# Wide products of a split-precision block: the 512-column and the 256-column product of each weight tile issued side by side

## The chip, the cores and the metric

The kernel runs on one core of a Trainium2 chip as one program. The metric is device time in microseconds of that core; the time before is 1039.65 us, the median of three runs (1038.55 to 1040.07). Durations and order of instructions come from one profiled execution, whose time from the first to the last instruction is 1037.0 us.

## The reference

The reference is two transformer-like blocks for 256 tokens of width 1024 in float32. The first has a sparse attention branch, a gated recurrence (HGRN2) and a short convolution, mixed by gates; the second has two layers, each with two kinds of attention. Three times the output goes through a squared-ReLU MLP with an inner width of 4096. The parts that matter here are the products of the normalised tokens with weights:

```python
h = _rmsnorm(x, ln_mix_g[l])
proj = h @ w_in[l]
...
h = _rmsnorm(x, ln_mlp_g[l])
x = x + jnp.square(jax.nn.relu(h @ w_mlp_up[l])) @ w_mlp_down[l]
...
def squared_relu_mlp(h, w_up, w_down):
    return jnp.square(jax.nn.relu(h @ w_up)) @ w_down
```

## The kernel before

All weights stream through the core once, in 339 units of 128 x 1024 floats (512 KB), in the order in which they are used. SyncE loads a unit into one of four slots of `raw`. A float32 product is made of three products in the fp32r type: a value is split into a high part, which is the value rounded by a copy to fp32r, and a low part, the difference. ScalarE writes the high part of a unit into one of eight slots of `whi` (line 1183, semaphore `hi_done`), VectorE subtracts it and writes `wlo` (line 1658, semaphore `lo_done`). TensorE then forms high x high, high x low and low x high into one PSUM tile, and its last matmul of a unit raises `used`, which frees the slot for a later unit.

The activations are split in the same way. For the normalised tokens `hTw` holds, for each of the eight blocks of 128 features (`kt`, 0 to 7), 512 columns: 256 tokens' high part and, next to it, the 256 tokens' low part; `hT[0]` is the first half.

Most products call `three` (lines 441 to 445), three matmuls for one `kt`. The up projections of the three MLPs and five input jobs (`WIDE`: cc, ch, cb, fq, fk) are wide: with the weight tile as the stationary operand, one matmul of 512 columns gives high x high and high x low side by side in one PSUM bank, and one of 256 columns adds low x high onto the first half of that bank. ScalarE copies the second half out once the unit is done (lines 1431 and 1212), VectorE adds it to the first (line 2083). For one unit the eight 512-column matmuls, one for each `kt`, stand in a row, and then the eight 256-column ones:

```python
pe.wait_ge(sem("hi_done"), r * 16 + (u + k + 1))
for kt in range(KT):
    pe.matmul(o, whi[:, slot, kt * P:(kt + 1) * P], hTw[:, kt, :], start=kt == 0, stop=False)
pe.wait_ge(sem("lo_done"), r * 16 + (u + k + 1))
for kt in range(KT):
    m = pe.matmul(o[:, 0:S], wlo[:, slot, kt * P:(kt + 1) * P], hT[0][:, kt, :],
                  start=False, stop=kt == KT - 1)
m.then_inc(sem("used"), 1)
```

This form stands in four places: `unit` for the input jobs (lines 483 to 490), `up` for the MLPs (lines 875 to 882), and two functions for the first units behind a norm, `first_units` (lines 528 to 548) and `up_first` (lines 840 to 858). Those two take three units at a time, the first four `kt` of each before the last four of each, because the second half of the normalised tokens is ready later; so their runs are four long. An MLP goes up(0), up(1), down(0), and then up(g), down(g-1) in turn, a group being four units up and four units down; down uses `three` with 512 columns. The order of TensorE's instructions is the order of the program text; each engine runs its own list, and semaphores alone join them.

Of the kernel before, what the change touches and what calls it, by code (L numbers as in the profile page):

```python
# [20 lines left out]
P = 128  # L21
S = 256
TT = S // P
D = 1024
KT = D // P
UNIT = 1024
RAW = 4
RING = 8
# [93 lines left out]
def model(nc, stream, const, small, pos, relb, rb2, gfin, x_in, scratch, decay, out):  # L122
    with ExitStack() as ctx:
# [5 lines left out]
        def sem(name):  # L129
            if name not in sems:  # L130
                sems[name] = ctx.enter_context(nc.semaphore(name))
            return sems[name]
# [3 lines left out]
        whi = sb("whi", [P, RING, UNIT], F32R)  # L136
        wlo = sb("wlo", [P, RING, UNIT], F32R)

        x = sb("x", [P, TT, D])
        hTw = sb("hT", [P, KT, 2 * S], F32R)  # L140
        hT = [hTw[:, :, 0:S], hTw[:, :, S:2 * S]]
# [167 lines left out]
        pair_of, c = {}, 0  # L309
# [130 lines left out]
        def _(pe):  # L440
# [11 lines left out]
            for n in order:  # L452
                k = JOBS[n]["kind"]
# [21 lines left out]
            def unit(name, k, X, mid=None):  # L475

                j = JOBS[name]
                u = j["u0"] + k
                if name in WIDE:
                    if k % 2 == 0:  # L480
                        j["bank"] = pair_free((name, k // 2))
                    o = ps[:, j["bank"] + k % 2, :]
                    pe.wait_ge(sem("hi_done"), u + 1)
                    for kt in range(KT):
                        pe.matmul(o, whi[:, u % RING, kt * P:(kt + 1) * P], hTw[:, kt, :], start=kt == 0, stop=False)  # L485
                    pe.wait_ge(sem("lo_done"), u + 1)
                    for kt in range(KT):
                        m = pe.matmul(o[:, 0:S], wlo[:, u % RING, kt * P:(kt + 1) * P], hT[0][:, kt, :], start=False,  # L488
                                      stop=kt == KT - 1)
                    m.then_inc(sem("used"), 1)  # L490
                    if mid is not None:
                        mid()
                    return
                if k == 0:
                    j["bank"] = pair_free(name)
                pe.wait_ge(sem("lo_done"), u + 1)
                b = j["bank"]
                if j["kind"] == "F":
                    o = ps[:, b + k // 2, (k % 2) * S:(k % 2 + 1) * S]
                    for kt in range(KT):  # L500
                        if mid is not None and kt == KT // 2:
                            mid()
                        m = three(o, wsl(u, kt * P, (kt + 1) * P), X(kt), kt == 0, kt == KT - 1)
                else:
                    w = j["cols"]
                    kts = range(k * j["kpu"], min((k + 1) * j["kpu"], j["nkt"]))
                    for t in range(TT):
                        for kt in kts:
                            c = (kt - kts[0]) * w
                            m = three(ps[:, b + t, 0:w], X(kt, t), wsl(u, c, c + w), kt == 0, kt == j["nkt"] - 1)  # L510
                        if name in ("wo0", "wo1") and k == j["n"] - 1 and t == 0:
                            m.then_inc(sem("acc"), 1)
                        if mid is not None and t == 0:
                            mid()
                m.then_inc(sem("used"), 1)

            def first_units(i, jobs):

                outs = []
                for name, k in jobs:  # L520
                    j = JOBS[name]
                    wide = name in WIDE
                    if k == 0:
                        j["bank"] = pair_free((name, 0) if wide else name)
                    o = ps[:, j["bank"] + k, :] if wide else ps[:, j["bank"] + k // 2, (k % 2) * S:(k % 2 + 1) * S]
                    outs.append((j["u0"] + k, o, k % 2 == 0 or wide, wide))
                for kts in (range(0, KT // 2), range(KT // 2, KT)):
                    for no, (u, o, opens, wide) in enumerate(outs):
                        if kts.start == 0 and no == 1:
                            turn_x(2 * i, 1)  # L530
                        pe.wait_ge(sem("lo_done"), u + 1)
                        for kt in kts:
                            if no == 0 and kt % 2 == 0:

                                pe.wait_ge(sem("n_lo"), 8 * i + kt // 2 + 1)
                            a, b = wsl(u, kt * P, (kt + 1) * P), h_all(kt)
                            if wide:
                                pe.matmul(o, a[0], hTw[:, kt, :], start=kt == 0, stop=False)
                            else:
                                pe.matmul(o, a[0], b[0], start=opens and kt == 0, stop=kt == KT - 1, skip_group_check=True)  # L540
                                pe.matmul(o, a[0], b[1], start=False, stop=kt == KT - 1, skip_group_check=True)  # L541
                                m = pe.matmul(o, a[1], b[0], start=False, stop=kt == KT - 1, skip_group_check=True)  # L542
                        if wide:
                            for kt in kts:
                                m = pe.matmul(o[:, 0:S], wlo[:, u % RING, kt * P:(kt + 1) * P], hT[0][:, kt, :],
                                              start=False, stop=kt == KT - 1)
                        if kts.start:
                            m.then_inc(sem("used"), 1)

# [284 lines left out]
            def mlp(i):  # L834
                base = JOBS[f"mlp{i}"]["u0"]

                def up_first(u):

                    b = [pair_free((f"mlp{i}", 0))]
                    for kts in (range(0, KT // 2), range(KT // 2, KT)):  # L840
                        for k in range(3):
                            if kts.start == 0 and k == 1:
                                turn_x(2 * i + 1, 1)
                            if kts.start == 0 and k == 2:
                                b.append(pair_free((f"mlp{i}", 1)))
                            o, slot = ps[:, b[k // 2] + k % 2, :], (u + k) % RING
                            pe.wait_ge(sem("hi_done"), u + k + 1)
                            for kt in kts:
                                if k == 0 and kt % 2 == 0:

                                    pe.wait_ge(sem("n_lo"), 4 * (2 * i + 1) + kt // 2 + 1)
                                pe.matmul(o, whi[:, slot, kt * P:(kt + 1) * P], hTw[:, kt, :], start=kt == 0, stop=False)  # L852
                            pe.wait_ge(sem("lo_done"), u + k + 1)
                            for kt in kts:
                                m = pe.matmul(o[:, 0:S], wlo[:, slot, kt * P:(kt + 1) * P], hT[0][:, kt, :],  # L855
                                              start=False, stop=kt == KT - 1)
                            if kts.start:
                                m.then_inc(sem("used"), 1)
                    return b[1]

                def up(g, u, r=0):

                    if g == 0:
                        b = up_first(u)
                    for k in range(3 if g == 0 else 0, 4):
                        half = 2 * g + k // 2
                        if half < 2:
                            if k % 2 == 0:
                                b = pair_free((f"mlp{i}", half))
                        elif k % 2 == 0:  # L870

                            pe.wait_ge(sem("m_sum"), r * 4 + (HALVES * i + half - 1))
                            b = 2 * ((pair_of[f"mlp{i}"] + half) % 2)
                        o, slot = ps[:, b + k % 2, :], (u + k) % RING
                        pe.wait_ge(sem("hi_done"), r * 16 + (u + k + 1))
                        for kt in range(KT):
                            pe.matmul(o, whi[:, slot, kt * P:(kt + 1) * P], hTw[:, kt, :], start=kt == 0, stop=False)  # L877
                        pe.wait_ge(sem("lo_done"), r * 16 + (u + k + 1))
                        for kt in range(KT):
                            m = pe.matmul(o[:, 0:S], wlo[:, slot, kt * P:(kt + 1) * P], hT[0][:, kt, :],  # L880
                                          start=False, stop=kt == KT - 1)
                        m.then_inc(sem("used"), 1)

                def down(g, u, r=0):
# [227 lines left out]
            for u, (name, k) in enumerate(seq):  # L1112
# [32 lines left out]
                if u in (16, 18):  # L1145
                    c = 0 if u == 16 else 1
# [1369 lines left out]
```

## Time and profile before

| what | value |
|---|---|
| median of three runs | 1039.65 us (1038.55 to 1040.07) |
| profiled execution, first to last instruction | 1037.0 us |
| TensorE matmul busy | 1028.1 us, 99%, 5808 matmuls |
| TensorE weight loads busy | 877.7 us, 85%, 5808 loads |
| VectorE busy | 720.1 us, 69% |
| ScalarE busy | 581.3 us, 56% |
| mean granted TensorE clock | 0.998 |
| bytes read from HBM | 183.14 MB, 178 GB/s over the span |

Busy time is the time in which at least one instruction of an engine is in flight. Matmuls overlap: a 512-column one is shown with some 390 ns, while the next starts sooner than that. What a matmul costs in a stream is therefore the distance between two starts, which a timeline shows, and not its mean duration. PE stands for matmuls and PEld for the weight loads ahead of them; L877 is line 877 of the program.

### The profile page before, as it was taken

What the parts mean: (1) busy time and instruction counts of PE and PEld (TensorE: products, weight loads), DVE (VectorE), ACT (ScalarE), POOL (GpSimd) and SP (SyncE); (2) the same over time, 40 slices, a digit from 0 to 9 for tenths busy, and PEclk for the clock granted to TensorE, in tenths of its full rate; (3) what the DMA queues carried; (4) which work ended last, traced back from release to release, by engine and by line L of the source; (5) the groups of instructions that cost most, each with busy time, mean ns of one, the idle gap of its engine ahead of it and who ended that gap; (6) DMA issues with size and microseconds to landing.
All of it is one profiled execution on the core that took longest, in us unless ns stands there. A gap on an engine that the chain in (4) does not pass through costs nothing.

```text
span 1037.0 us, 16297 instructions
## 1 busy us (share of the span) xinstructions
PE 1028.1 (99%) x5808; PEld 877.7 (85%) x5808; DVE 720.1 (69%) x1156; ACT 581.3 (56%) x871; POOL 1.0 (0%) x8
## 2 busy tenths in 40 slices
PE   9999999999999999999999999999999999999997
PEld 7998788788888888888878888888998878888886
DVE  6898669687866565578776756666678669565663
ACT  6646575664654444464666545444569757444542
POOL 0000000000000000000000000000000000000000
PEclk9999999999999999999999999999999999999999
DMA  8855445455565656547424755656355336665541
GB/s 282 288 182 169 143 142 192 154 187 178 184 206 188 194 195 227 176 139 254 144 76 140 247 187 183 201 185 197 121 189 164 121 122 210 205 206 190 183 142 40
DMA packets 53846, 184.96 MB, mean 178 GB/s; under 512 B 6000, under 2 KB 9504, under 8 KB 53792
## 3 DMA queue, kind: packets, MB, share of 16 engines
q1 hardware_dynamic: 52736, 183.17, 54.1%
q10 hardware_dynamic: 1056, 1.06, 0.3%
q8 instruction: 35, 0.57, 0.2%
q14 instruction: 19, 0.16, 0.0%
HBM read 183.14 MB, written 1.07 MB: 178 GB/s over the span
## 4 chain that ended last, share of the span: by engine, by line
PE 98%; DVE 1%; DMA 0%; ACT 0%; issue 0%; SPq 0%; ACTq 0%; DVEq 0%
PE ps L443 19%; PE ps L444 19%; PE ps L445 19%; PE ps L877 15%; PE ps L880 8%; PE ps L485 3%; PE ps L561 3%; PE ps L649 2%; PE ps L488 2%; PE ps L852 2%; PE ps L673 1%; PE ps L855 1%; DMA x<-x_in 0%; PE ps L542 0%; PE ps L541 0%; PE ps L540 0%
## 5 line engine op out<-in xcount | busy, mean ns | idle before, releaser
L1658 DVE TENSOR_TENSOR wlo<-raw,whi 128x1024 fp32r<-128x1024 f32 x338 | 409.9, 1222 | 157.5 <-ACT whi L1183 154.3
L1183 ACT ACTIVATE whi<-raw 128x1024 fp32r<-128x1024 f32 x338 | 353.3, 1057 | 176.6 <-PE ps L445 120.8
L443 PE MATMUL ps<-whi,y_hi 128*128 128x512 f32 (+1 forms) x524 | 206.3, 394 | 0.0
L444 PE MATMUL ps<-wlo,y_hi 128*128 128x512 f32 (+1 forms) x524 | 203.6, 389 | 0.0
L445 PE MATMUL ps<-whi,y_lo 128*128 128x512 f32 (+1 forms) x524 | 203.5, 388 | 0.0
L877 PE MATMUL ps<-hT,whi 128*128 128x512 f32 x696 | 173.8, 392 | 0.0
L877 PEld LDWEIGHTS ps<-hT,whi 128*128 128x128 f32 x696 | 126.3, 189 | 23.4
L445 PEld LDWEIGHTS ps<-whi,y_lo 128*128 128x128 f32 x524 | 98.4, 188 | 20.6
L443 PEld LDWEIGHTS ps<-whi,y_hi 128*128 128x128 f32 x524 | 98.5, 188 | 19.2 <-issue 0.5
L444 PEld LDWEIGHTS ps<-wlo,y_hi 128*128 128x128 f32 x524 | 98.6, 188 | 18.5
L880 PEld LDWEIGHTS ps<-hT,wlo 128*128 128x128 f32 x696 | 94.9, 190 | 6.8
L880 PE MATMUL ps<-hT,wlo 128*128 128x256 f32 x696 | 97.0, 282 | 0.0
L443 PE MATMUL ps<-whi,hT 128*128 128x512 f32 (+3 forms) x248 | 94.2, 380 | 0.1
L445 PE MATMUL ps<-whi,hT 128*128 128x512 f32 (+3 forms) x248 | 92.6, 373 | 0.0
L444 PE MATMUL ps<-wlo,hT 128*128 128x512 f32 (+3 forms) x248 | 92.5, 373 | 0.0
L1431 ACT ACTIVATE arena<-ps 128x512 f32<-128x512 f32 x48 | 28.6, 595 | 67.8 <-PE ps L880 67.7
L2083 DVE TENSOR_TENSOR arena<-ps,arena 128x512 f32<-128x512 f32 x48 | 33.1, 690 | 43.2 <-ACT arena L1431 43.2
L443 PE MATMUL ps<-hT,whi 128*128 128x256 f32 x192 | 55.4, 288 | 0.0
L443 PEld LDWEIGHTS ps<-whi,hT 128*128 128x128 f32 x248 | 46.6, 188 | 9.2 <-DVE wlo L1821 0.8
L444 PE MATMUL ps<-hT,whi 128*128 128x256 f32 x192 | 54.3, 283 | 0.0
L445 PE MATMUL ps<-hT,wlo 128*128 128x256 f32 x192 | 54.3, 283 | 0.0
L445 PEld LDWEIGHTS ps<-whi,hT 128*128 128x128 f32 x248 | 46.6, 188 | 8.0
(274 smaller groups left out, 1143.7 us busy)
## 6 DMA issues: line engine op xcount, KB each, us to landing
raw<-stream SPq DMA_DIRECT2D x338, 512.0 KB, 4.0
x<-x_in SPq DMA_DIRECT2D x2, 512.0 KB, 4.2
arena<-scratch ACTq DMA_DIRECT2D x1, 1024.0 KB, 10.6
arena<-rb SPq DMA_DIRECT2D x1, 1024.0 KB, 6.3
bm<-decay SPq DMA_DIRECT2D x1, 1024.0 KB, 6.3
out<-arena SPq DMA_DIRECT2D x2, 320.0 KB, 2.2
cst<-const SPq DMA_DIRECT2D x1, 520.0 KB, 7.8
raw<-stream SPq DMA_DIRECT2D x2, 256.0 KB, 5.3
```

What stands on the lines that cost most here:

```text
L443: pe.matmul(o, a[0], b[0], start=start, stop=False)
L444: pe.matmul(o, a[0], b[1], start=False, stop=False)
L445: return pe.matmul(o, a[1], b[0], start=False, stop=stop)
L485: pe.matmul(o, whi[:, u % RING, kt * P:(kt + 1) * P], hTw[:, kt, :], start=kt == 0, stop=False)
L488: m = pe.matmul(o[:, 0:S], wlo[:, u % RING, kt * P:(kt + 1) * P], hT[0][:, kt, :], start=False, stop=kt == KT - 1)
L561: return pe.transpose(o, i, cst[0:n, C_ID:C_ID + n])
L877: pe.matmul(o, whi[:, slot, kt * P:(kt + 1) * P], hTw[:, kt, :], start=kt == 0, stop=False)
L880: m = pe.matmul(o[:, 0:S], wlo[:, slot, kt * P:(kt + 1) * P], hT[0][:, kt, :], start=False, stop=kt == KT - 1)
L1183: act.activation(whi[:, u % RING, :], raw[:, u % RAW, :], ACT.Copy).then_inc(sem("hi_done"), 1)
L1431: act.activation(crossed[:, half % 2, :, :], ps[:, b:b + 2, S:2 * S], ACT.Copy).then_inc(sem("m_cross"), 1)
L1658: dve.tensor_tensor(wlo[:, u % RING, :], raw[:, u % RAW, :], whi[:, u % RING, :].bitcast(F32), ALU.subtract).then_inc(sem("lo_done"), 1)
L2083: dve.tensor_tensor(v, ps[:, b:b + 2, 0:S], crossed[:, half % 2, :, :], ALU.add).then_inc(sem("m_sum"), 1)
```

## The change

A new function `both` issues the 512-column and the 256-column matmul of one `kt` one behind the other, and the four places call it in one loop over `kt`. The wait for the low part of the unit now stands ahead of the loop; the wait for the high part is left out, as the low part is made from it. In `first_units`, which waited for the low part already, the second loop is dropped.

```diff
@@ unit
-                    pe.wait_ge(sem("hi_done"), u + 1)
-                    for kt in range(KT):
-                        pe.matmul(o, whi[:, u % RING, kt * P:(kt + 1) * P], hTw[:, kt, :], start=kt == 0, stop=False)
                     pe.wait_ge(sem("lo_done"), u + 1)
                     for kt in range(KT):
-                        m = pe.matmul(o[:, 0:S], wlo[:, u % RING, kt * P:(kt + 1) * P], hT[0][:, kt, :], start=False,
-                                      stop=kt == KT - 1)
+                        m = both(o, u % RING, kt)
                     m.then_inc(sem("used"), 1)
...
+            def both(o, slot, kt):
+
+                c = slice(kt * P, (kt + 1) * P)
+                pe.matmul(o, whi[:, slot, c], hTw[:, kt, :], start=kt == 0, stop=False)
+                return pe.matmul(o[:, 0:S], wlo[:, slot, c], hT[0][:, kt, :], start=False, stop=kt == KT - 1)
...
@@ first_units
                             if wide:
-                                pe.matmul(o, a[0], hTw[:, kt, :], start=kt == 0, stop=False)
+                                m = both(o, u % RING, kt)
...
-                        if wide:
-                            for kt in kts:
-                                m = pe.matmul(o[:, 0:S], wlo[:, u % RING, kt * P:(kt + 1) * P], hT[0][:, kt, :],
-                                              start=False, stop=kt == KT - 1)
...
@@ up_first
-                            pe.wait_ge(sem("hi_done"), u + k + 1)
+                            pe.wait_ge(sem("lo_done"), u + k + 1)
                             for kt in kts:
...
-                                pe.matmul(o, whi[:, slot, kt * P:(kt + 1) * P], hTw[:, kt, :], start=kt == 0, stop=False)
-                            pe.wait_ge(sem("lo_done"), u + k + 1)
-                            for kt in kts:
-                                m = pe.matmul(o[:, 0:S], wlo[:, slot, kt * P:(kt + 1) * P], hT[0][:, kt, :],
-                                              start=False, stop=kt == KT - 1)
+                                m = both(o, slot, kt)
...
@@ up
-                        pe.wait_ge(sem("hi_done"), r * 16 + (u + k + 1))
-                        for kt in range(KT):
-                            pe.matmul(o, whi[:, slot, kt * P:(kt + 1) * P], hTw[:, kt, :], start=kt == 0, stop=False)
                         pe.wait_ge(sem("lo_done"), r * 16 + (u + k + 1))
                         for kt in range(KT):
-                            m = pe.matmul(o[:, 0:S], wlo[:, slot, kt * P:(kt + 1) * P], hT[0][:, kt, :],
-                                          start=False, stop=kt == KT - 1)
+                            m = both(o, slot, kt)
```

## Rows read from the trace of the kernel before

**Rows 1.** The page: busy time by engine, granted clock in 40 slices, chain by engine.

```profile
PE 1028.1 (99%) x5808; PEld 877.7 (85%) x5808; DVE 720.1 (69%) x1156; ACT 581.3 (56%) x871; POOL 1.0 (0%) x8
...
PEclk9999999999999999999999999999999999999999
...
PE 98%; DVE 1%; DMA 0%; ACT 0%; issue 0%; SPq 0%; ACTq 0%; DVEq 0%
```

**Rows 2.** Waits: engine line <- releaser: us in total, times, longest us.

```profile
ACT whi L1183 <- PE ps L445: 120.8, 74, 3.0
...
PE ps L561 <- ACT arena L1294: 1.2, 1, 1.2
...
PE ps L699 <- POOL arena L1637: 1.0, 1, 1.0
```

**Rows 3.** Matmul groups by line and form: count | busy us, mean ns | idle before.

```profile
L877 PE MATMUL ps<-hT,whi 128*128 128x512 f32 x696 | 173.8, 392 | 0.0
L880 PE MATMUL ps<-hT,wlo 128*128 128x256 f32 x696 | 97.0, 282 | 0.0
...
L485 PE MATMUL ps<-hT,whi 128*128 128x512 f32 x144 | 36.8, 397 | 0.0
...
L852 PE MATMUL ps<-hT,whi 128*128 128x512 f32 x72 | 19.8, 396 | 0.0
...
L538 PE MATMUL ps<-hT,whi 128*128 128x512 f32 x16 | 4.4, 398 | 0.0
```

**Rows 4.** Timelines of VectorE at 450 and TensorE at 460: start, length in us.

```profile
450.43 2.37 DVE L1658 TENSOR_TENSOR wlo<-raw,whi 128x1024 fp32r<-128x1024 f32 x2 [0.27 <-ACT whi L1183]
...
460.60 2.00 PE L485 MATMUL ps<-hT,whi 128*128 128x512 f32 x8
```

**Rows 5.** Chain of work in order of time, 273 to 312: start, length, piece.

```profile
276.44 1.84 PE ps L877 x8
...
284.81 1.84 PE ps L877 x8
...
298.51 1.81 PE ps L877 x8
300.33 0.95 PE ps L880 x8
301.28 1.84 PE ps L877 x8
```

**Rows 6.** TensorE's timeline, a down group behind an up unit, 48 starts of 512 columns.

```profile
287.44 0.40 PE L443 MATMUL ps<-whi,y_hi 128*128 128x512 f32 x1
287.68 0.40 PE L444 MATMUL ps<-wlo,y_hi 128*128 128x512 f32 x1
...
288.60 0.39 PE L445 MATMUL ps<-whi,y_lo 128*128 128x512 f32 x1
...
298.12 0.39 PE L445 MATMUL ps<-whi,y_lo 128*128 128x512 f32 x1
```

**Rows 7.** TensorE's timeline, a run of 256 columns; 20 starts from the first row.

```profile
509.62 0.28 PE L444 MATMUL ps<-hT,whi 128*128 128x256 f32 x1
...
511.90 0.28 PE L445 MATMUL ps<-hT,wlo 128*128 128x256 f32 x1
```

**Rows 8.** Weight loads by line and form, 500 to 502.5, such a run.

```profile
L444 PEld LDWEIGHTS ps<-hT,whi 128*128 128x128 f32 x7 | 1.3, 191 | 0.0
```

**Rows 9.** TensorE's timeline, the units split into runs of four.

```profile
446.13 1.08 PE L538 MATMUL ps<-hT,whi 128*128 128x512 f32 x4
...
447.52 0.28 PE L540 MATMUL ps<-hT,whi 128*128 128x256 f32 x1
...
857.93 1.09 PE L852 MATMUL ps<-hT,whi 128*128 128x512 f32 x4
...
862.14 0.63 PE L877 MATMUL ps<-hT,whi 128*128 128x512 f32 x2
```

## The prediction

> **What bounds the kernel now.** The first view to read is the page's busy times and the chain that ended last [rows 1]. TensorE is busy for 1028.1 of 1037.0 us, 98% of the chain is matmuls, and its clock row is at the top digit in all 40 slices. A busy TensorE is not yet a TensorE at its peak, so the second view is TensorE's own list of waits [rows 2]: two waits, 1.2 and 1.0 us, neither on a weight tile. The kernel is one stream of matmuls, issued back to back, and its time is the sum of the distances from each matmul's start to the next one's. The other engines can only matter if they come late, and [rows 2] show them waiting for TensorE (ScalarE's copies of weights to whi waited 120.8 us for a slot that a matmul frees).
>
> The groups by line and form [rows 3] say how much of the stream the change touches: 696 + 144 + 72 + 16 = 928 products of 512 columns and 928 of 256, so 928 pairs in 116 tiles (weight units) of eight pairs. 105 of these units run 8 + 8, and 11 (lines 852/855 and 538/545) run 4 + 4 + 4 + 4. The mean durations there (392 and 282 ns) overlap their neighbours and are no price; the price is the distance from start to start, which the timelines give.
>
> **The change part by part.**
>
> *What is removed and added.* No matmul, weight load, column, DMA or vector instruction is added or removed. Each unit loses one wait (hi_done; the 4 + 4 units, where they had it, likewise), and the wait for the low part moves ahead of the unit's first 512-column product, some 1.8 us earlier: that is how long the 512-column piece lasts [rows 5]. What else changes is the order of 16 matmuls with their 16 weight loads inside one unit, in one PSUM bank.
>
> *The earlier wait: nothing.* Behind it stands the whole matmul stream, so a late low part would cost its lateness in full. I matched the n-th write of wlo with the n-th unit over the trace, for all wide units but the two of the mixed first blocks: the shortest lead is 8.9 us. That unit's low part is the first of the two writes that start at 450.43 and last 2.37 us together, so it ends near 451.7, and its matmuls start at 460.60 [rows 4]. 1.8 us out of 8.9 leave 7.1 us of cover; if that cover were gone, each microsecond of lateness would cost one per unit. The waits that remain (the bank pair, the chunks of the normalised x) stay where they were. DMA and the splits of weights are released by the unit's last matmul, as before, so nothing in them moves but by the length of a unit.
>
> *The order: the whole question.* Three prices come from long, even stretches. A run of 512-column products takes 288.60 to 298.12 for 42 steps, 226.7 ns each [rows 6]. A run of 256-column products takes 509.62 to 511.90 for 19 steps, 120.0 ns each [rows 7]. So a pair at these even prices costs 346.7 ns, and eight cost 2.774 us. A unit now costs more: 276.44 to 284.81 in the chain is three units in 8.37 us, 2.79 each, when the unit ahead ended in 256-column products; and 298.51 to 301.28, 2.77 us, when 512-column products stood ahead [rows 5]. The difference lies at the switches. The first five steps of 512 columns after a run of 256 take 287.44 to 288.60, 1.16 us, or 232 ns each, 27 ns above five even ones [rows 6]; this is also 1.84 against 1.81 for the piece of eight [rows 5]. The other way round, the switch gives a little back: the piece of eight 256-column products after 512s reads 0.95 us, and 7 x 0.120 of it leave 0.110 for the first; the unit of 2.77 us less 8 x 0.2267 and 7 x 0.120 leaves 0.116 [rows 5]. I take 113 ns between them, 7 under the even price.
>
> The base: of the 87 units of lines 877/880, 18 follow a down group (six ups a layer, three layers), so the mean is (69 x 2.79 + 18 x 2.77) / 87 = 2.786 us; 105 units make 292.5 us. The 11 split units run blocks of 4 + 4 in 1.40 us (857.93 to 862.14 is three blocks, 4.21 us, 350.8 ns a pair) [rows 9], 30.9 us. Together 323.4 us of the span.
>
> After the change a unit is sixteen switches. The even price, 346.7 x 928 = 321.7 us, is the value I take, 1.7 us less than the base. The reason is that in an alternation a first 512-column step after a 256 is followed at once by a first 256-column step after a 512, and the two surcharges have opposite signs; the rest of the 27 ns is spread over the second to fifth product of a 512 run, which no longer exist. A weight load's mean is 191 ns, but in a 256 run the loads follow each other at 120 ns with no idle time between them [rows 7, 8], so if the load is what sets 120 there, a 256 followed by any load still costs 120, and a 512 covers its load in full: the same sum.
>
> The bounds of a pair, from the nearest rows. Below: both steps at their short form, 226.7 + 113 = 339.7 ns, 315.2 us, a gain of 8.2. Above: both at their long form, 232 + 120 = 352 ns, 326.7 us, a loss of 3.3; the very first step after a 256 run reads 0.24 us (287.44 to 287.68, to the nearest 10 ns), and with that alone repeated a pair would be 360 ns and the loss 10.7. No run of 512 or 256 in the rows falls under the lower end, so a larger gain is excluded as far as they go. The value is nearest to the rows of even runs because these hold for hundreds of products; the rows of short runs [rows 9] pull it up: 350.8 ns where the kind changes every four, but 446.13 to 447.52, 1.39 us or 347.5 ns a pair, in another such block.
>
> *A rule of the Trainium skill against the change.* The rows show steps that depend on what ran before, 226.7 or 232 ns for the same 512 columns [rows 6]. The page "TensorE: Matmul & The Clock Gate" of the Trainium skill, section "Back-to-back issue gap", gives the warm gap by the columns alone, N/2.4 + 2.5 ns; as an estimate from that page a pair would be 325 ns in either order and the change worth nothing. The even rows (226.7 and 120.0) disagree with its figures, and the switches disagree with its independence of order. The same page's section on what each phase is for lets the next weights load while the present matmul runs, with a read port of its own; that too would leave the order without effect, as far as a load fits under a 256-column product.
>
> **The rivals.**
>
> *The switch loss stays (slower).* Place: the start of each 512-column product that follows a 256-column one. If the surcharge there recurs in full and the 256 steps stay at 118 to 120, the price is that of the 4 + 4 blocks or the long forms: 350.8 to 352 ns a pair, 325.5 to 326.7 us, 2.1 to 3.3 us more: 1041.8 to 1043.0. For it: the cost per pair rises as the kind changes more often, from 226.7 + 120.0 through 2.79/8 = 349 ns to 350.8. Against it: the block at 347.5 ns and the small credit of each first 256. It decides from a pair above 348.5 ns, today's mean.
>
> *Each product hides the other's load (faster).* 339.7 ns a pair, 8.2 us less, 1031.4. For it: the first 256 after a 512 does step 7 ns faster. Against it: no 512-column product after a 256 is seen at the short price in [rows 6].
>
> *The order is free.* Then the unit stays at 2.786 us for a reason that is not the switches, and the time stays at 1039.65. For it: the differences are 20 to 30 ns on 2.79 us. Against it: the 27 ns follow the switch wherever the lines change, also into the down projection, which the change doesn't touch [rows 6].
>
> *The change doesn't do what it says* would need TensorE to run matmuls out of program order; the rows show them in order everywhere, and I give this nothing of its own.
>
> **How the numbers follow.** Profiled span 1037.0 us; the median of the runs is 1039.65, so 2.65 us lie around the span and are kept. Forecast: 1039.65 - 1.7 = 1037.95, or 1038.0. Chances: even price 0.40, switch loss 0.34, short forms 0.14, order free 0.12. About 0.2% (2.1 us, so below 1037.6 or above 1041.7) is what a measurement of this kernel can tell from no change; the three runs span 1.5 us. The even price gives 0.12 to faster and 0.28 to same; the switch loss 0.25 to slower and 0.09 to same; the short forms 0.13 to faster and 0.01 to same; the free order 0.12 to same. Faster 0.25, same 0.50, slower 0.25. For 8 in 10 the range reaches a microsecond past the slower rival's time and most of the way to the faster one's: 1033.0 to 1044.0; the even price by itself has 1036.5 to 1039.5.
>
> **What would show it.** The new trace should have one line of helper for all 928 pairs, alternating 512 and 256 columns, and units of eight pairs in the chain or timeline at 2.77 us; 2.72 speaks for the short forms, 2.81 and more for the switch loss, 2.79 for the free order. The down projection's first five steps should still be near 232 ns each if the loss follows one 256-column product, and near 226.7 if it takes a run of them. TensorE's list of waits should not gain a row for wlo; if it does, the lead was misread. The forecast is wrong if the pair differs from 346.7 by more than 2 ns, or if any other line's time per product moves.

## The result and the profile after

The changed kernel takes 1041.66 us (1041.52 to 1041.76), 1.0025 times the kernel before, with a 95% interval of 1.0017 to 1.0033: slower by 2.9 us, in the profiled execution too (1039.9 against 1037.0). The kernel before stands here at 1038.77 us, the median of nine runs; the 1039.65 us that the forecast starts from was the median of the first three. The forecast was 1038.0 and no measurable change, 1.7 us less than before; the range of 1033.0 to 1044.0 holds the time, the direction is the slower rival's.

The page after shows the same stream, a little longer: busy time by engine, the clock, and the chain's shares.

```profile
PE 1030.9 (99%) x5808; PEld 875.4 (84%) x5808; DVE 719.7 (69%) x1156; ACT 581.5 (56%) x871; POOL 1.0 (0%) x8
...
PEclk9999999999999999999999999999999999999999
...
PE 98%; DVE 1%; DMA 0%; ACT 0%; issue 0%; SPq 0%; ACTq 0%; DVEq 0%
```

The counts, the clock and the share of matmuls are those of [rows 1]. TensorE's list of waits has no new row either; its two are the old ones [rows 2], 1.4 and 1.0 us:

```profile
PE ps L559 <- ACT arena L1284: 1.4, 1, 1.4
PE ps L697 <- POOL arena L1627: 1.0, 1, 1.0
```

So the 2.9 us are in the steps between matmuls. Lines 516 and 517 are the two products of `both`. The first fence is TensorE's timeline after (start, length in us) of an up group behind a down group: its first pairs, its last, and the first products of the next down group.

```profile
320.70 0.39 PE L516 MATMUL ps<-hT,whi 128*128 128x512 f32 x1
320.93 0.28 PE L517 MATMUL ps<-hT,wlo 128*128 128x256 f32 x1
321.04 0.40 PE L516 MATMUL ps<-hT,whi 128*128 128x512 f32 x1
...
331.64 0.40 PE L516 MATMUL ps<-hT,whi 128*128 128x512 f32 x1
...
331.99 0.40 PE L443 MATMUL ps<-whi,y_hi 128*128 128x512 f32 x1
...
333.17 0.39 PE L445 MATMUL ps<-whi,y_lo 128*128 128x512 f32 x1
...
334.78 0.39 PE L443 MATMUL ps<-whi,y_hi 128*128 128x512 f32 x1
```

A pair is one 512-column product and the 256-column one behind it. From 321.04 to 331.64 there are 30 pairs in 10.60 us, 353.3 ns each. The second fence is the same view of the same two lines elsewhere, in the first groups of the second MLP, which follow transposes:

```profile
566.22 0.40 PE L516 MATMUL ps<-hT,whi 128*128 128x512 f32 x1
566.45 0.28 PE L517 MATMUL ps<-hT,wlo 128*128 128x256 f32 x1
...
576.62 0.40 PE L516 MATMUL ps<-hT,whi 128*128 128x512 f32 x1
```

Thirty pairs in 10.40 us: 346.7 ns each, the forecast's price to the digit. The same code, with the same operands' shapes, runs at either of two rates, and keeps to it for as long as the alternation lasts. I call the pattern of steps a rhythm. In the trace's starts the slow rhythm repeats after three pairs (233 + 117, 241 + 120, 236 + 113 ns), the fast one after one or two (230 + 117, or 231 + 112 and 233 + 117). Counted by stretches, 268 of the 928 pairs are in the fast rhythm. All 18 up groups that follow a down group, 576 pairs, are in the slow one.

The same stretch in the kernel before, such a group and the start of the down group behind it:

```profile
298.35 1.98 PE L877 MATMUL ps<-hT,whi 128*128 128x512 f32 x8
...
309.50 0.40 PE L443 MATMUL ps<-whi,y_hi 128*128 128x512 f32 x1
...
312.24 0.39 PE L443 MATMUL ps<-whi,y_hi 128*128 128x512 f32 x1
```

The sum, from the traces' starts in ns: such a group takes 11.29 us from its first start to the down group's (320.70 to 331.99), against 11.15 before (298.35 to 309.50): 0.144 us more, 2.6 us for 18. The first twelve steps of the down group behind it take 2.78 us (331.99 to 334.78) against 2.75 (309.50 to 312.24): 0.036 us more, 0.65 us for 18. The first two up groups of each MLP, in the fast rhythm, give back 0.10, 0.15 and 0.15 us. The stretch with the input units of the first block loses 0.19 us, that of the second gains 0.11. Together 2.9.

### The profile page after: what moved, and what is told of

Read it like the earlier page. It is cut to its first block, busy times and chain, and to the rows that moved or that the text cites. A ratio compares the mean times of both kernels' runs of the same rounds, so it can differ in the third digit from the quotient of the medians.

```text
span 1039.9 us, 16297 instructions
## 1 busy us (share of the span) xinstructions
PE 1030.9 (99%) x5808; PEld 875.4 (84%) x5808; DVE 719.7 (69%) x1156; ACT 581.5 (56%) x871; POOL 1.0 (0%) x8
## 4 chain that ended last, share of the span: by engine, by line
PE 98%; DVE 1%; DMA 0%; ACT 0%; issue 0%; SPq 0%; ACTq 0%; DVEq 0%
PE ps L516 21%; PE ps L443 19%; PE ps L445 19%; PE ps L444 19%; PE ps L517 11%; PE ps L559 3%; PE ps L647 2%; PE ps L671 1%; DMA x<-x_in 0%; PE ps L544 0%; PE ps L543 0%; PE ps L542 0%; PE ps L1097 0%; PE ps L1054 0%; PE ps L1064 0%; PE ps L752 0%
## 5 line engine op out<-in xcount | busy, mean ns | idle before, releaser
L1173 ACT ACTIVATE whi<-raw 128x1024 fp32r<-128x1024 f32 x338 | 353.3, 1056 | 180.6 <-PE ps L445 118.5
L516 PE MATMUL ps<-hT,whi 128*128 128x512 f32 x928 | 328.4, 398 | 0.0
L517 PE MATMUL ps<-hT,wlo 128*128 128x256 f32 x928 | 259.7, 280 | 0.0
L516 PEld LDWEIGHTS ps<-hT,whi 128*128 128x128 f32 x928 | 174.3, 188 | 42.0 <-issue 0.3
L517 PEld LDWEIGHTS ps<-hT,wlo 128*128 128x128 f32 x928 | 175.0, 189 | 0.9
L445 PE MATMUL ps<-hT,wlo 128*128 128x256 f32 x192 | 54.3, 283 | 0.0
```

Of the source, the lines that this page charges most:

```text
L445: return pe.matmul(o, a[1], b[0], start=False, stop=stop)
L516: pe.matmul(o, whi[:, slot, c], hTw[:, kt, :], start=kt == 0, stop=False)
L517: return pe.matmul(o[:, 0:S], wlo[:, slot, c], hT[0][:, kt, :], start=False, stop=kt == KT - 1)
L1173: act.activation(whi[:, u % RING, :], raw[:, u % RAW, :], ACT.Copy).then_inc(sem("hi_done"), 1)
```

## The experiments

**One part alone: the earlier wait.**

```diff
-pe.wait_ge(sem("hi_done"), ...)
+pe.wait_ge(sem("lo_done"), ...)
 ...  eight products of 512 columns
-pe.wait_ge(sem("lo_done"), ...)
 ...  eight products of 256 columns
```

> The kernel before with one part of the change alone: the wait for the low part of the weights stands ahead of the eight 512-column products and the wait for the high part is gone, but the products keep their order, eight and eight (only the mixed first units of the second block stay as they were). If the order of the products is what costs (my theory), this is 1038.8 us, the kernel before, within 0.7 us. If the earlier wait costs part of the 2.9 us, it is above 1039.7, and at 1041.7 it is the whole cause.

Measured: 1038.67 against 1038.58 us beside it, ratio 1.0002 (0.9992 to 1.0011). The earlier wait costs nothing that can be measured; what is left of the change is the order.

**Another first unit.** The first of the four units of a group behind a down group has another order, the other three alternate.

```diff
-for kt in range(KT):
-    m = both(o, slot, kt)
+m = ordered(o, slot, FIRST[i, g] if k == 0 and (i, g) in FIRST else runs())
```

> The changed kernel, but in the six kinds of MLP up groups that follow a down group (three times each) the first of the four units is issued in another order, the other three alternate: first layer 2+2 then alternating, and 3+3 then alternating; second layer 4+4 then alternating, and a skewed order in which the 512-column products run one ahead; third layer one in which the 256-column product goes first from the second tile on, and 8+8. Theory of rhythms: alternation repeats itself at one of two rates, 346.7 or 353.3 ns a pair, and what ran just before it decides which; then the three alternating units of the six groups are not all at 353, some at 346.7, each constant over its three repeats. Theory of a fixed switch loss: all six go on at about 353 ns, since each 512-column product still follows a 256-column one. The time lies between 1038.5 and 1042 us by the first, 1041 to 1042 by the second.

Measured: 1040.82 us against 1038.58, ratio 1.0021 (1.0010 to 1.0031). My expectation missed: none of the six entries turned the group to the fast rhythm; the last three units take 2.82 to 2.83 us each behind all of them. TensorE's timeline behind a first unit of eight and eight:

```profile
910.48 1.98 PE L524 MATMUL ps<-hT,whi 128*128 128x512 f32 x8
912.29 1.11 PE L526 MATMUL ps<-hT,wlo 128*128 128x256 f32 x8
913.25 0.40 PE L524 MATMUL ps<-hT,whi 128*128 128x512 f32 x1
...
921.73 0.40 PE L443 MATMUL ps<-whi,y_hi 128*128 128x512 f32 x1
```

The 24 pairs behind it take 8.48 us, 353.3 ns each. This alone would fit a fixed loss at every switch.

**A spare product ahead of the group.**

```diff
+if k == 0:
+    for w in AHEAD.get((i, g), ()):
+        pe.matmul(o[:, 0:w], whi[:, slot, 0:P], hTw[:, 0, 0:w], start=True, stop=True)
 for kt in range(KT):
     m = both(o, slot, kt)
```

> The changed kernel with a spare product in front of each MLP up group that follows a down group, written to a PSUM bank that the first real product then clears: first layer one of 128 columns, and one of 256; second layer one of 512, and one of 384; third layer two of 128, and one of 64. Eighteen groups, so some 18 x 0.1 to 0.2 us, 2 to 4 us, are added. Theory of rhythms: the entry decides; the 512-column one leaves 353.3 ns a pair (it is what ran there already), and at least one of the narrow ones turns the 32 pairs behind it to 346.7. Fixed switch loss: all six groups stay at 353 ns.

Measured: 1044.00 us against 1038.58, ratio 1.0051 (1.0031 to 1.0071). Five of the six spares left the group slow; two products of 128 columns turned it, in all three repeats. TensorE's timeline of that group, and below it of one behind a single product of 64 columns:

```profile
891.03 0.33 PE L904 MATMUL ps<-hT,whi 128*128 128x128 f32 x2
...
891.61 0.39 PE L516 MATMUL ps<-hT,whi 128*128 128x512 f32 x1
...
902.35 0.40 PE L443 MATMUL ps<-whi,y_hi 128*128 128x512 f32 x1
...
913.24 0.19 PE L904 MATMUL ps<-hT,whi 128*128 128x64 f32 x1
...
913.70 0.40 PE L516 MATMUL ps<-hT,whi 128*128 128x512 f32 x1
...
924.65 0.40 PE L443 MATMUL ps<-whi,y_hi 128*128 128x512 f32 x1
```

Each fence part is 31 pairs from the second 512-column product: 10.74 us (346.5 ns each) and 10.95 us (353.2). The first is the group that starts at 888.92 in the trace of the changed kernel, there in the slow rhythm at 353.3 ns: the same place, code and operands, and only what ran just before differs. A fixed loss for each switch can't give that. The two spares don't pay: with them the group takes 11.32 us (891.03 to 902.35).

**A cut early in the group.** No spare columns, but narrower pieces.

```diff
+SPLIT = {(0, 2): {("B", 0): (128, 128)}, (0, 3): {("A", 0): (128, 128, 256)},
+         (1, 2): {("B", 0): (128, 128), ("B", 1): (128, 128)}, (2, 2): {("A", 0): (128,) * 4},
+         (2, 3): {("B", 0): (64,) * 4}}
...
+m = split(o, slot, SPLIT.get((i, g), {}) if k == 0 else {})
```

> The changed kernel with one product in front of or early in an MLP up group cut into narrower pieces over the same columns, so that the entry into the alternation differs without spare work (each cut adds a weight load): first layer, the first tile's 256-column product as 128+128, and its 512-column product as 128+128+256; second layer, the 256-column products of two tiles as 128+128, and in the other kind of group the last product of the down group ahead as 256+128+128; third layer, the first 512-column product as four of 128, and the first 256-column one as four of 64. Theory of rhythms: since two spare products of 128 columns turned the group to 346.7 ns a pair, one or more of the cuts with two or more pieces of 128 do the same; the others stay at 353.3. If only something ahead of the whole group can turn it, none of the cuts inside does, and the cut in the down group does.

Measured: 1043.32 us against 1038.62, ratio 1.0046 (1.0031 to 1.0061). Two cuts turned the group: the first 256-column product as 128 + 128, and the first 512-column product as four of 128. Cutting two 256-column products left it slow, as did the pieces 128 + 128 + 256, the four of 64, and the cut in the down group. So something inside the group can turn it too, and one cut turned it where the same cut made twice did not. None of it pays: the best, with one cut product, is

```profile
298.34 0.39 PE L530 MATMUL ps<-hT,whi 128*128 128x512 f32 x1
298.56 0.33 PE L530 MATMUL ps<-hT,wlo 128*128 128x128 f32 x2
...
309.54 0.39 PE L443 MATMUL ps<-whi,y_hi 128*128 128x512 f32 x1
```

in TensorE's timeline, 11.20 us for the group, over the 11.15 before.

**Other orders in the whole group.**

```diff
+EACH = {(0, 2): runs(2, 2, 2, 2), (0, 3): lagged(), (1, 2): turned(), (1, 3): mirrored(), (2, 3): runs(4, 4)}
...
+m = ordered(o, slot, EACH.get((i, g), runs()))
```

> The changed kernel, but the six kinds of MLP up groups that follow a down group have another order in all four units: first layer runs of 2+2, and the skewed order with the 512-column products one ahead; second layer 256-column product first from the second tile on, and mirrored pairs (512, 256, 256, 512); third layer 16+16 over two units, and 4+4. Fixed switch loss of about 20 ns for each change from 256 to 512 columns, as in the unit of 8+8: about 347.9 ns a pair for 16+16, 349.2 for 8+8, 351.7 for 4+4, 356.7 for 2+2 and mirrored. Theory of rhythms: no such order by run length; each pattern has its own repeating rate, some at 346.7 or below, and 16+16 near 347.9 since its long runs settle.

Measured: 1038.65 us against 1038.58, ratio 1.0000 (0.9990 to 1.0011). From the first start of a group to the down group's: 16 + 16 takes 11.11 us, 2 + 2 11.14, mirrored 11.14, 256 first 11.18, 4 + 4 11.20, skewed 11.26, alternating 11.29, and eight and eight, as before, 11.15. TensorE's timeline of 2 + 2 and of 4 + 4:

```profile
298.36 0.61 PE L524 MATMUL ps<-hT,whi 128*128 128x512 f32 x2
...
309.50 0.40 PE L443 MATMUL ps<-whi,y_hi 128*128 128x512 f32 x1
...
908.86 1.07 PE L524 MATMUL ps<-hT,whi 128*128 128x512 f32 x4
...
920.05 0.40 PE L443 MATMUL ps<-whi,y_hi 128*128 128x512 f32 x1
```

2 + 2 has twice the switches of 4 + 4 and is 0.06 us faster. That is against a fixed loss, though for 16 + 16 its price came close (347.9 x 32 = 11.13).

**Another width of the second product.** Part of the low term is left out or extra columns are added, so only the steps are read.

```diff
+w = WIDTH.get((i, g), S)
...
+m = pe.matmul(o[:, 0:w], wlo[:, slot, c], hTw[:, kt, 0:w], start=False, stop=kt == KT - 1)
```

> The changed kernel with another width of the second product in the six kinds of MLP up groups that follow a down group, so part of the low term is left out or extra columns are added, and only the steps are of use: first layer 240 and 224 columns, second layer 192 and 128, third layer 288 and 384. If the weight load sets the step of the narrow product (a floor of some 113 to 120 ns), the pair stops falling below 256 columns: about 347 to 353 ns at 240, 224, 192 and 128 alike. If the columns set it, the pair is the columns over 2.4 GHz plus 27 to 33 ns: 340 to 347 at 240, 333 to 340 at 224, 320 to 327 at 192, 293 to 300 at 128, 360 to 367 at 288, 400 to 407 at 384. Both leave open which of the two rhythms each width takes.

Measured: 1042.29 us against 1038.62, ratio 1.0037 (1.0023 to 1.0052). Neither expectation as written: a floor is there, but under both rhythms. The pair settles at 340.0 ns with 240, 192 and 128 columns alike and 343 with 224; above 256 columns it grows with them, 363 with 288 and 407 with 384, as the second expectation has it. TensorE's timeline with 128 columns:

```profile
614.37 0.45 PE L875 MATMUL ps<-hT,whi 128*128 128x512 f32 x1
614.65 0.22 PE L876 MATMUL ps<-hT,wlo 128*128 128x128 f32 x1
...
624.92 0.44 PE L443 MATMUL ps<-whi,y_hi 128*128 128x512 f32 x1
```

That is 31 pairs in 10.55 us, 340.3. Less the even step of 226.7 [rows 6], a narrow product costs 113 ns, however narrow. The timeline with the weight loads (PEld) shows what has become the limit:

```profile
618.06 0.22 PE L876 MATMUL ps<-hT,wlo 128*128 128x128 f32 x1
618.06 0.19 PEld L875 LDWEIGHTS ps<-hT,whi 128*128 128x128 f32 x1
618.12 0.44 PE L875 MATMUL ps<-hT,whi 128*128 128x512 f32 x1
618.17 0.19 PEld L876 LDWEIGHTS ps<-hT,wlo 128*128 128x128 f32 x1
```

At 256 columns each load starts 2 to 5 ns behind the product ahead of it. Here the second load starts 0.05 us behind its product, and 0.11 us behind the load before. So I read the 113 ns as set by the loads, which here don't follow each other faster. That it is the load's own time is not shown: no run changed the load, and in the kernel before transposes with 96 weight columns (line 1107) and with 128 (line 561) step alike, at 109 ns. The Trainium skill's page "TensorE: Matmul & The Clock Gate", section "LDWEIGHTS (loading the stationary operand)", gives P/1.2 ns; for 128 columns that is an estimate of 107 ns, beside the 109 and 113 of these runs. A product of 256 columns, with its even step of 120.0 ns, lies just above this floor, and the two rhythms lie 6.7 and 13.3 ns above it.

**The loss located: undo the groups, or change them alone.** The first run undoes the alternation in the 18 groups, as shown; the second makes it there alone, in the kernel before.

```diff
-for kt in range(KT):
-    m = both(o, slot, kt)
+if g >= 2:
+    m = in_a_row(o, slot)
+else:
+    for kt in range(KT):
+        m = both(o, slot, kt)
```

> The changed kernel with one part undone: the 18 MLP up groups that follow a down group go back to eight and eight; the other wide units alternate. If the whole loss sits in the slow rhythm of these groups, which by the traces cost 181 ns more each, 3.26 us, with the down group's first products behind them, this lies 3.3 us under the changed kernel and 0.3 under the one before: 1038.3 if that one is 1038.6. If every switch costs alike, the part undone is 72 of 116 units, 62% of the loss, and the time is 1.1 us above the kernel before.

> The kernel before with one part of the change alone: only the 18 MLP up groups that follow a down group alternate. If the loss sits in their rhythm, 3.3 us above the kernel before: 1041.9 if that one is 1038.6, a little more than the whole change costs. If every switch costs alike, 62% of 2.9 us: 1040.4.

Measured: with the groups undone 1038.40 us, ratio 0.9997 (0.9988 to 1.0006); with the groups alone changed 1042.06 us, ratio 1.0032 (1.0020 to 1.0044); the kernel before stood at 1038.67 beside both. The alternation in these 18 groups, where the traces show the slow rhythm, is the whole loss, and a little more; a share of 62% would have been 1.1 us above and 1040.4.

**A version from the traces.** Sixteen and sixteen behind a down group, alternation in the first up groups, where it runs fast. Input units of the first block go back to eight and eight, in the first form eight of them, in the second all twelve; the code below shows the groups alone.

```diff
+for p, z in pair:
+    for kt in range(KT):
+        pe.matmul(p, whi[:, z, kt * P:(kt + 1) * P], hTw[:, kt, :], start=kt == 0, stop=False)
+for p, z in pair:
+    for kt in range(KT):
+        m = pe.matmul(p[:, 0:S], wlo[:, z, kt * P:(kt + 1) * P], hT[0][:, kt, :], start=False, stop=kt == KT - 1)
+    m.then_inc(sem("used"), 1)
```

> A version built from what the traces showed: MLP up groups that follow a down group take two units together, sixteen 512-column products and then sixteen 256-column ones; the alternation stays where it ran at 346.7 ns a pair (the first two up groups of each MLP, the conv and second block's input units behind transposes); eight input units of the first block go back to eight and eight. Worked out from the traces: 18 x 0.04 us less than before in the groups, 3 x 0.13 in the first up groups, 0.2 in the input jobs: 1.3 us less than the kernel before, about 1037.3 if that one is 1038.6. If the rates carry over badly it is 1038.6 or more.

> The version with sixteen and sixteen in the up groups behind a down group, with all twelve wide input units of the first block back at eight and eight (some of them had grown when their neighbour's order changed, 0.08 us together); the first two up groups of each MLP and the second block's wide input units alternate. By the traces 0.08 us under the earlier one, 1.1 us under the kernel before: 1037.5 if that one is 1038.6. If it is 1038.6 or more, the gain of the earlier one was noise.

Measured: 1037.60 us, ratio 0.9991 (0.9982 to 1.0000), and for the second form 1037.56 us, ratio 0.9990 (0.9981 to 0.9999), against 1038.62 and 1038.67. The time is some 4 us under the changed kernel and 1.0 to 1.1 us under the kernel before. This gain over the kernel before is at the edge of what the runs can tell, as the intervals end at 1.0000 and 0.9999; in the traces the 18 groups give 0.04 us each, 0.7 us. The two forms don't differ measurably. TensorE's timeline of one group of the second form:

```profile
298.04 3.79 PE L888 MATMUL ps<-hT,whi 128*128 128x512 f32 x16
301.67 2.08 PE L891 MATMUL ps<-hT,wlo 128*128 128x256 f32 x16
303.58 3.82 PE L888 MATMUL ps<-hT,whi 128*128 128x512 f32 x16
...
309.15 0.40 PE L443 MATMUL ps<-whi,y_hi 128*128 128x512 f32 x1
```

## Why the prediction was wrong

The step that failed is "The even price, 346.7 x 928 = 321.7 us, is the value I take". It took alternation to have one price, reached by two surcharges that cancel. They cancel in the fast rhythm only, 231 + 112 and 233 + 117 ns; there the 268 pairs bear out price and mechanism. In 576 pairs behind down groups the pair costs 353.3 ns, 6.6 more than priced; the first 512-column step's 0.24 us, which I had set aside as read to the nearest 10 ns, recurs there in every third pair.

Point by point. What bounds the kernel: right; no wait appeared, and the time moved with the steps. The earlier wait at nothing: right, 1.0002. The even prices and the base: right. The upper bound of a pair, 352 ns: too low by 1.3. The slower rival had the difference (2.1 to 3.3 us against 2.9) and a price near that of the slow rhythm, but its mechanism, a loss at each switch, falls: a fast rhythm with as many switches exists, and two spare products select it. So its difference was right for another reason. "Each product hides the other's load" did not occur at 256 columns; its 339.7 ns is what narrower products reach. "The order is free" falls with the group runs. The growth of cost with the number of switches, 349 to 350.8 ns [rows 5, 9], was no rule: 2 + 2 costs less than 4 + 4. The same 4 + 4 pattern at two prices, 350.8 and 347.5 ns [rows 9], was the sign that one pattern can run at two rates.

What stays open is why 256 columns allow two rhythms, and what in an entry selects one. The runs show that it is what ran just before or early in the group, not the place, and that it isn't simply the width of the last product: one of 128 columns did nothing, two did. Transposes ahead don't decide it either: of the input units behind them, those that start at 93.15 and 100.52 in the trace after are fast, those at 105.10 and 112.55 slow.

## What to carry to other kernels

Where a product's even step (here 120 ns) is close to the floor that narrower products reach (113 ns), the price of a matmul may be no constant: sum over the repeating pattern as it runs, and look for the same pattern at other places of the trace before pricing a new one. A change that pays a few nanoseconds at each of a thousand matmuls is judged by its steady stretches, each behind its own kind of entry. Long runs of one width (16 + 16) were the cheapest of the orders tried here.

## What the runs showed of the hardware

The alternation locks into one of two rates, 346.7 or 353.3 ns a pair, and holds it over unit boundaries until other work comes between. The order does matter, 11.11 to 11.29 us for the same 64 products. The formula N/2.4 + 2.5 ns in the Trainium skill's page "TensorE: Matmul & The Clock Gate", section "Back-to-back issue gap", has the columns alone; the page gives it for an isolated product, and the prediction's estimate of 325 ns a pair applied it to a stream. The way a rhythm ends can cost as well: behind these groups the first twelve steps of the down group take 2.78 us, against 2.75 before. It isn't a price of the slow rhythm as such: behind a slow group with a spare product of 256 columns ahead they take 2.73.
